# The whole down projection with tokens stationary, and a token by token tail

**Profile.** The page is one execution under the profiler, slowest core; times in us unless marked ns, Lnnn a source line. Parts: engine busy times, 40 slices in busy tenths (PEclk is TensorE's granted clock), DMA queues, the critical chain, the costliest instruction groups (busy, mean ns, idle before and its releaser), DMA issues.

```text
span 361.5 us, 6067 instructions; the slowest of 8 cores (358.6 to 361.5 us)
## 1 busy us (share of the span) xinstructions
PE 352.2 (97%) x2536; PEld 331.9 (92%) x2536; DVE 191.7 (53%) x310; ACT 125.4 (35%) x214; POOL 32.0 (9%) x49
## 2 busy tenths in 40 slices
PE   5999999999999999999999999999999999999994
PEld 5999899888889999999999888999999999998894
DVE  1771189975003479722346664142368752699543
ACT  2756785074102297110024062003223321338012
POOL 1010031070000008100300000030000000000000
PEclk9899999999999999999999999999999999999999
DMA  6999983600005699855999998999999999990801
GB/s 148 303 334 323 318 277 101 199 0 2 0 0 208 187 299 194 221 195 206 299 328 341 295 324 269 339 294 293 341 323 335 295 306 297 297 296 2 286 5 59
DMA packets 24390, 82.59 MB, mean 228 GB/s; under 512 B 4249, under 2 KB 4761, under 8 KB 23339
## 3 DMA queue, kind: packets, MB, share of 16 engines
q1 hardware_dynamic: 23067, 78.14, 68.7%
q10 hardware_dynamic: 1296, 4.06, 3.8%
HBM read 78.98 MB, written 3.21 MB: 227 GB/s over the span
## 4 chain that ended last, share of the span: by engine, by line
PE 90%; DMA 5%; ACT 2%; DVE 1%; SPq 1%; issue 0%; ACTq 0%
PE pm L1142 38%; PE pm L1153 11%; PE pm L1245 4%; PE pm L1243 4%; PE pm L1244 4%; DMA raw<-in_weights 3%; PE pm L1463 2%; PE pm L1464 2%; PE pm L1465 2%; PE pm L1382 2%; PE pm L1497 2%; PE pm L1383 2%; PE pm L1384 2%; PE pm L1164 2%; PE pm L1302 2%; PE pm L1304 2%
## 5 line engine op out<-in xcount | busy, mean ns | idle before, releaser
L1142 PE MATMUL pm<-xg,raw 128*128 128x129 f32 x832 | 93.6, 274 | 0.0
L1142 PEld LDWEIGHTS pm<-xg,raw 128*128 128x128 f32 x832 | 93.2, 191 | 0.0
L490 ACT ACTIVATE w_hi<-raw 128x1024 fp32r<-128x1024 f32 x22 | 22.7, 1054 | 49.0 <-DMA raw<-in_weights 35.2
L746 DVE TENSOR_TENSOR w_lo<-raw,w_hi 128x1024 fp32r<-128x1024 f32 x20 | 25.3, 1278 | 8.1 <-ACT w_hi L490 7.9
L1074 DVE TENSOR_TENSOR ab<-pm,rb 128x258 f32<-128x258 f32 x22 | 9.3, 425 | 30.0 <-PE pm L1142 24.8
L699 ACT ACTIVATE ab<-ab 128x129 f32<-128x129 f32 x22 | 6.8, 312 | 50.3 <-DVE ab L1074 50.3
L1142 PE MATMUL pm<-xog,raw 128*128 128x129 f32 (+1 forms) x192 | 23.2, 278 | 0.0
L1142 PEld LDWEIGHTS pm<-xog,raw 128*128 128x128 f32 x192 | 22.7, 191 | 0.0
L1243 PE MATMUL pm<-w_hi,xp_hi 128*128 128x512 f32 x56 | 21.9, 391 | 0.0
L1245 PE MATMUL pm<-w_lo,xp_hi 128*128 128x512 f32 x56 | 21.8, 389 | 0.0
L1244 PE MATMUL pm<-w_hi,xp_lo 128*128 128x512 f32 x56 | 21.8, 389 | 0.0
(11 more groups left out here) (297 smaller groups left out, 685.8 us busy)
## 6 DMA issues: line engine op xcount, KB each, us to landing
raw<-in_weights SPq DMA_DIRECT2D x117, 512.0 KB, 7.8
extra<-in_weights ACTq DMA_DIRECT2D x7, 512.0 KB, 8.6
xp<-in_x_before SPq DMA_DIRECT2D x7, 448.0 KB, 10.1
xt<-in_x_rows SPq DMA_DIRECT2D x3, 1024.0 KB, 20.5
xt<-in_x_rows SPq DMA_DIRECT2D x2, 512.0 KB, 21.2
mem<-in_mem SPq DMA_DIRECT2D x1, 1024.0 KB, 6.5
kc<-in_cache_k SPq DMA_DIRECT2D x1, 1024.0 KB, 8.1
vc<-in_cache_v SPq DMA_DIRECT2D x1, 1024.0 KB, 9.4
```

The source lines that it names most:

```text
L490: act.activation(w_hi[high(m)][:, :, :], raw[n % NSLOT][:, :, :], ACT.Copy).then_inc(hi_made, 1)
L746: dve.tensor_tensor((w_hi[4 + n % 2] if n < 4 else w_lo[n % NSLOT])[:, :, :], raw[n % NSLOT][:, :, :], w_hi[high(m)][:, :, :].bitcast(F32) ...
L1142: last = pe.matmul(out, raw[u % NSLOT][:, k, :], x[:, k, cols], start=k == 0, stop=k == KB - 1)
```

**Old kernel.**

| what | value |
|---|---|
| time, median of 3 runs | 362.56 us (361.83 to 385.0) |
| the profiled execution's own time | 363.23 us |
| its span, slowest core (7) | 361.5 us, the cores 358.6 to 361.5 us |
| mean granted TensorE clock, core 7 | 0.994 |
| TensorE matmuls (PE) | 352.2 us busy, 97% |
| TensorE weight loads (PEld, they overlap PE) | 331.9 us busy, 92% |
| VectorE (DVE) | 191.7 us, 53% |
| ScalarE (ACT) | 125.4 us, 35% |
| GpSimd (POOL) | 32.0 us, 9% |
| chain that ended last, by engine | PE 90%, DMA 5%, ACT 2%, DVE 1% |
| HBM | 78.98 MB read, 3.21 MB written |

**Computes.**

```python
D_MODEL, D_FF, EPS = 1024, 2816, 1e-6

def rmsnorm(x, g):
    return x * lax.rsqrt(jnp.mean(x * x, axis=-1, keepdims=True) + EPS) * g

    x = x + concat(A, B) @ w_out
    x = x + cross_attend(rmsnorm(x, g_cross), mem_k, mem_v, w_cq, w_co)
    a, bgate = split(rmsnorm(x, g_ffn) @ w_ffn_in, 2)
    x = x + (silu(a) * bgate) @ w_ffn_out
return rmsnorm(x, g_final)
```

**Patch.** All 1024 output features now go through the fp32r form with tokens stationary, so a down unit is again one plain block of 128 weight rows, there are 22 of them to split, and the float32 matmuls with weights stationary are gone. Eight units are fetched ahead in place of seven, and twelve are split during the ffn stage in place of eleven. Of the last ten, GpSimd makes the low parts of 13, 15, 17 and 19 and VectorE the others. The low parts of the last two go to buffers of their own. The residual is turned to token rows (eight blocks in place of six), the prompt tokens' final norm has one factor for each partition, and the sample token's sums are eight matmuls against a column of ones. The output goes out in two stores, both from SyncE.

```diff
-TM = 768
-TU = 17
-EXTRA = 7
+EXTRA = 8
 THIGH = 13
-LATE = 12
+LATE = FB - 2
 EARLY = 3
...
-
+POOL_LOW = (13, 15, 17, 19)
...
+        rb_at = spot[0]
         rb = put("rb", [P, PRE + XC])
...
+        row_ss, row_bias, row_root, sroot, xs, gs, ssqr, sq_sum = (
+            put(n, [P, w], at=c2 + 16544 + 32 * m)
+            for m, (n, w) in enumerate((("row_ss", 2), ("row_bias", 1), ("row_root", 1), ("sroot", 1), ("xs", KB), ("gs", KB), ("ssqr", KB), ("sq_sum", 1))))
+        x4t, y_all, grow, sacc = (put(n, [P, w], at=c2 + o) for n, w, o in (
+            ("x4t", D, 0), ("y_all", YW, 4096), ("grow", D, 8224), ("sacc", D, 12320)))
+        dump = put("dump", [P, D], at=b0 + 11264)
+        extra = [put(f"extra{n}", [P, KB, P], at=c0 + 4096 * n if n < 7 else rb_at) for n in range(EXTRA)]
+        extra_lo = [put(f"extra_lo{n}", [P, KB, P], F32R, at=c0 + 4096 * n if n < 7 else rb_at) for n in range(EXTRA)]
...
+            sp.wait_ge(y_half_made, 1)
+            sp.dma_start(t["y"][:, KB + W:YW], y_all[:, KB + W:YW]).then_inc(stored, 16)
             sp.wait_ge(y_made, 2)
-            sp.dma_start(t["y"][:, W:YW], y_all[:, W:YW]).then_inc(stored, 16)
+            sp.dma_start(t["y"][:, 0:KB + W], y_all[:, 0:KB + W]).then_inc(stored, 16)
...
-            def end_gain(d):
-                pool.wait_ge(x4_made, 1 if d == TB else 3)
-                pool.tensor_tensor(xg[:, d, :], xres[:, d, :], g_fin[:, d:d + 1].to_broadcast([P, NC]),
-                                   ALU.mult).then_inc(x4g_made, 1)
-
...
+            for n, j in enumerate(POOL_LOW):
+                pool.wait_ge(hi_made, len(SPLIT) + j + 1)
+                pool.wait_ge(part_added, PARTS + 2 * j + 2 - 2)
+                pool.tensor_tensor(down_low(j)[:, :, :], down_raw(j)[:, :, :], down_high(j)[:, :, :].bitcast(F32),
+                                   ALU.subtract).then_inc(pool_low, 1)
...
-                width = D if j < TU - 1 else W
-                act.activation(flat_unit(down_high(j))[:, 0:width], flat_unit(down_raw(j))[:, 0:width], ACT.Copy).then_inc(hi_made, 1)
+                act.activation(down_high(j)[:, :, :], down_raw(j)[:, :, :], ACT.Copy).then_inc(hi_made, 1)
...
-            for j in range(len(DOWN_AT), TU):
+            for j in range(len(DOWN_AT), FB):
                 down_hi(j)
-                if j == len(DOWN_AT) + 2:
-                    for n, (a, b) in enumerate(((0, W), (W, TM))):
+                if j == len(DOWN_AT) + 3:
+                    for n in range(2):
                         act.wait_ge(turned, n + 1)
-                        act.activation(x3t[:, a:b], bank[n][:, 0:b - a], ACT.Copy).then_inc(turned_made, 1)
...
+                        act.activation(x4t[:, n * W:(n + 1) * W], bank[n][:, :], ACT.Copy).then_inc(turned_made, 1)
+
+            for n in range(2):
+                cols = slice(n * W, (n + 1) * W)
                 act.wait_ge(x4t_made, n + 1)
-                act.activation(x3t[:, a:b], x4t[:, a:b], ACT.Square, accum_out=row_ss[:, n:n + 1]).then_inc(row_ss_made, 1)
...
+                act.activation(dump[:, cols], x4t[:, cols], ACT.Square, accum_out=row_ss[:, n:n + 1]).then_inc(row_ss_made, 1)
+            act.wait_ge(row_ss_made, ROW_SUMS + 2)
+            act.wait_ge(bias_made, 1)
+            step(act.activation(row_root[:, :], row_ss[:, 1:2], ACT.Ln, scale=1.0 / D, bias=row_bias[:, 0:1]))
+            act.activation(row_root[:, :], row_root[:, :], ACT.Exp, scale=-0.5).then_inc(row_root_made, 1)
+            act.wait_ge(row_root_made, 1)
+            act.wait_ge(x4t_made, 3)
+            act.activation(y_all[:, KB + W:YW], y_all[:, KB + W:YW], ACT.Copy, scale=row_root[:, 0:1]).then_inc(y_half_made, 1)
             act.wait_ge(ss4_done, 1)
-            step(act.activation(rb4[:, :], bank[4][:, 0:NC], ACT.Ln, scale=1.0 / D, bias=eps[:, 0:1]))
-            act.activation(rb4[:, :], rb4[:, :], ACT.Exp, scale=-0.5).then_inc(rb4_made, 1)
-            act.wait_ge(ss4_done, 2)
-            step(act.activation(row_root[:, :], bank[5][:, 0:1], ACT.Ln, scale=1.0 / D, bias=row_bias[:, 0:1]))
-            act.activation(row_root[:, :], row_root[:, :], ACT.Exp, scale=-0.5).then_inc(rb4_made, 1)
-            act.wait_ge(rb4_made, 2)
-            act.wait_ge(x4t_made, 3)
-            step(act.activation(y_all[:, 0:W], x4t[:, 0:W], ACT.Copy, scale=row_root[:, 0:1]))
-            act.dma_start(t["y"][:, 0:W], y_all[:, 0:W]).then_inc(stored, 16)
+            step(act.activation(sroot[:, :], bank[4][:, 0:1], ACT.Ln, scale=1.0 / D, bias=eps[:, 0:1]))
+            act.activation(sroot[:, :], sroot[:, :], ACT.Exp, scale=-0.5).then_inc(row_root_made, 1)
...
             def sample_part(j):
 
                 dve.wait_ge(*use_of(DOWN + j))
-                for k, half, at, width in UNIT_PIECES[j]:
-                    dve.wait_ge(s_made, k + 1)
-                    w = flat_unit(down_raw(j))[:, at:at + width]
-                    out = sacc[:, half * W:half * W + width]
-                    if k == 0:
-                        dve.tensor_scalar(out, w, s[:, k, OWN:NC], None, ALU.mult).then_inc(part_added, 1)
+                dve.wait_ge(s_made, j + 1)
+                if j:
+                    dve.wait_ge(part_added, added[0])
+                for half in range(2):
+                    cols = slice(half * W, (half + 1) * W)
+                    w, out = flat_unit(down_raw(j))[:, cols], sacc[:, cols]
+                    if j == 0:
+                        dve.tensor_scalar(out, w, s[:, j, OWN:NC], None, ALU.mult).then_inc(part_added, 1)
                     else:
-                        dve.wait_ge(part_added, added[0])
-                        dve.scalar_tensor_tensor(out, w, s[:, k, OWN:NC], out, ALU.mult, ALU.add).then_inc(part_added, 1)
-                    added[0] += 1
+                        dve.scalar_tensor_tensor(out, w, s[:, j, OWN:NC], out, ALU.mult, ALU.add).then_inc(part_added, 1)
+                added[0] += 2
...
-                width = D if j < TU - 1 else W
-                dve.tensor_tensor(flat_unit(down_low(j))[:, 0:width], flat_unit(down_raw(j))[:, 0:width],
-                                  flat_unit(down_high(j))[:, 0:width].bitcast(F32), ALU.subtract).then_inc(lo_made, 1)
+                dve.tensor_tensor(down_low(j)[:, :, :], down_raw(j)[:, :, :], down_high(j)[:, :, :].bitcast(F32),
+                                  ALU.subtract).then_inc(lo_made, 1)
...
-            for j in range(len(DOWN_AT), TU):
+            for j in range(len(DOWN_AT), LATE, 2):
+                sample_part(j + 1)
                 down_part(j)
...
+            for j in range(LATE, FB):
+                down_part(j)
+
+            for j in range(LATE, FB):
                 sample_part(j)
...
+            for n in range(2):
+                cols = slice(n * W, (n + 1) * W)
+                dve.wait_ge(down_done, n + 1)
+                dve.tensor_tensor(x4t[:, cols], bank[6 + n][:, :], x4t[:, cols], ALU.add).then_inc(x4t_made, 1)
             dve.wait_ge(small_in, 32)
             dve.wait_ge(x4t_made, 2)
-            dve.tensor_tensor(x4t[:, :], x4t[:, :], grow[:, :], ALU.mult).then_inc(x4t_made, 1)
...
+            dve.tensor_tensor(y_all[:, KB + W:YW], x4t[:, W:D], grow[:, W:D], ALU.mult).then_inc(x4t_made, 1)
+            dve.wait_ge(row_ss_made, ROW_SUMS + 1)
+            dve.tensor_scalar(row_bias[:, :], row_ss[:, 0:1], 1.0 / D, EPS, ALU.mult, ALU.add).then_inc(bias_made, 1)
+
+            dve.wait_ge(turned, 3)
+            step(dve.tensor_tensor(xs[:, :].unsqueeze(2), xres[:, :, OWN:NC], bank[0][:, 0:KB].unsqueeze(2), ALU.add))
+            step(dve.tensor_tensor(ssqr[:, :], xs[:, :], xs[:, :], ALU.mult))
+            dve.tensor_reduce(sq_sum[:, :], ssqr[:, :], AX_X, ALU.add).then_inc(sq_sum_made, 1)
+            step(dve.tensor_tensor(gs[:, :], xs[:, :], g_fin, ALU.mult))
+            dve.wait_ge(row_root_made, 1)
+            dve.scalar_tensor_tensor(y_all[:, KB:KB + W], x4t[:, 0:W], row_root[:, 0:1], grow[:, 0:W], ALU.mult, ALU.mult).then_inc(y_made, 1)
+            dve.wait_ge(row_root_made, 2)
+            dve.tensor_scalar(y_all[:, 0:KB], gs[:, :], sroot[:, 0:1], None, ALU.mult).then_inc(y_made, 1)
...
-                for half, (j, at), width in down_pieces(k):
-                    pe.wait_ge(lo_made, len(SPLIT) + j + 1)
-                    wh, wl = (flat_unit(w)[:, at:at + width] for w in (down_high(j), down_low(j)))
-                    out = bank[6 + half][:, 0:width]
+                if k in POOL_LOW:
+                    pe.wait_ge(pool_low, POOLED + POOL_LOW.index(k) + 1)
+                else:
+                    pe.wait_ge(lo_made, len(SPLIT) + k + 1 - sum(j < k for j in POOL_LOW))
+                for half in range(2):
+                    wh, wl = (flat_unit(w)[:, half * W:(half + 1) * W] for w in (down_high(k), down_low(k)))
+                    out = bank[6 + half][:, :]
                     pe.matmul(out, s_hi[:, k, :], wh, start=k == 0, stop=False)
```

(117 more changed lines are left out.)

**Estimate beforehand.** TensorE was taken to bound the changed stretch, gaining only 0.1 us there; the tail shrinks from 8.6 to 6.7 us, so the end comes 2.0 us earlier, at 359.5 us. Predicted time 360.5 us, range 358.9 to 363.4 us.

**After the run.** The kernel now needs 1.1% more time.

The kernel became slower: 366.81 us (median of 6, 366.10 to 387.6) beside 362.94 us of the kernel before (median of 6), a ratio of 1.011 with a 95% interval of 1.009 to 1.013. That is within 2%, but about 4 us in the direction that was not forecast.

A forecast was written before the change was run, and what follows sets the result against it.

The forecast's parts named there:

- the one on VectorE's side: Down stage from 321 us: VectorE's ten sample rows and six low parts make 22.4 us, fitting within TensorE's 31 us.
- The strongest way to the other side: Last four fetches land after 7.8 us and GpSimd, sharing memory access with VectorE, takes twice as long: about 364 us.
- the 3.2 us forecast for it: GpSimd's low part of 1024 columns in the down stage, scaled from 400 ns for 129 columns.
- late fetches: The last four weight-row fetches land after 7.8 us, where a landing in 4 us was assumed.
- TensorE's own work: Down stage: 1024 columns want 30.9 us and eight transposes 0.9 us; last down matmul ends near 352.8 us.
- The new tail: Chain behind the last matmul, from VectorE's add of 512 columns to the store: 6.7 us in place of 8.6.
- 3 to 5 us to spare: Rows 18 to 21: row 18 fetchable near 334.5 us, landing in 4 us, wanted by TensorE from 347 us on.

**Why the prediction was wrong.**

The forecast was 360.5 us, 2.0 us faster, on the ground that the tail gets shorter and nothing else on the path changes. It took 366.81 us, 1.011 of the kernel before.

**The step that failed** was the one on VectorE's side: "VectorE has ten sample rows of 1.5 us and six low parts of 1.23 us left at 321 us, 22.4 us of work within TensorE's 31 us". It added durations that had been read where GpSimd stood still, and so put at nothing what GpSimd's own share of the low parts would cost VectorE. Four GpSimd subtractions of 1024 columns run in that stretch, 2.4 us each, and while one of them ran, VectorE's two-input instruction beside it made next to no headway: four of the sample's products (the sample token's weight rows, added up on VectorE) took up to 2.96 us in place of 0.75 us, about 8.8 us in all. VectorE needed 31 us for its list, and the low part of weight row 18 was ready at 350.0 us, where TensorE had wanted it at 346.9.

**The main cause of the measured outcome** is that GpSimd's subtractions stop VectorE, which feeds TensorE. With GpSimd's four low parts given to VectorE, and nothing else changed, the kernel took 360.42 us in one execution (361.99 us for the kernel before beside it), although VectorE then had 4.9 us more to do. With four GpSimd subtractions put beside that kernel whose results nobody needs, it took 369.55 us, again in one execution; the spans of the single cores bear both out, with medians of 357.6 and 366.5 us over 20 and 22 of them. With memsets in the same places, 11.5 us of them and no reads, the cores' spans stayed where they were (355.9 to 358.9 us; 356.5 to 358.0 without). The Trainium skill, "SBUF — State Buffer", section "SBUF: two separate sides", says that VectorE and GpSimd have one pair of ports in common, that whoever starts first keeps it for the whole instruction, and that a VectorE instruction with two SBUF inputs is concerned only against a GpSimd instruction that reads SBUF; by that rule the rows are just what one expects, 2.96 us beside the subtraction and 0.75 us beside the memset.

**What it costs, in parts.** The median span of a core whose granted clock was above 0.98 is, beside that of the kernel before in the same session, 3.5 us longer as changed (363.05 and 359.55 us), 1.5 us longer when 12 matmuls that nobody needs keep TensorE busy through most of the wait (360.4 and 358.9 us), and 2.0 us shorter with no low parts on GpSimd (357.6 and 359.6 us). So of some 5.5 us in all, about 2.0 us were half clock after the wait and 3.5 us the wait itself. In the changed kernel the matmuls behind the wait of 3.28 us ran at a granted clock of 0.50 on seven of eight cores, with 0.43 us between starts and not 0.23. The Trainium skill, "TensorE: Matmul & The Clock Gate", section "What's actually happening", describes these two levels as tied to how busy the engine has lately been, and the run with the 12 added matmuls agrees: with TensorE busy the clock stayed at 1.00.

**The strongest way to the other side** that the prediction named, with 364 us, came near but turned round. It said that GpSimd shares its access to memory with VectorE and is itself slowed to twice its time. GpSimd took 2.4 us, less than the 3.2 us forecast for it, and stood only once, for 0.9 us. The engine that paid was VectorE. Its other half, late fetches, played no part: on the slowest core row 18's unit had landed by 335.6 us, 11 us before TensorE wanted it, and without GpSimd's low parts the same fetches led to no wait.

**What held.** TensorE's own work was forecast at 31.7 us from the first down matmul to the last; with GpSimd idle it ran from 318.49 to 350.18 us on one core, 31.7 us. The new tail was forecast at 6.7 us and took 6.3 us there (350.18 to 356.5 us) and 6.4 us in the changed kernel, where the old one took 8.6 us. The whole without GpSimd's part came out 1.6 us faster, where 2.0 us had been forecast for the full change. The prediction saw "3 to 5 us to spare" for the units' landing; what was left behind VectorE was thinner even with GpSimd idle: row 18's low part was done 0.4 to 1.6 us before TensorE reached that row, on one core at 342.99 us for 344.59 us.

**What to carry to other kernels.**

Moving a two-input elementwise instruction from VectorE to GpSimd need not take it off VectorE, if VectorE has two-input work on SBUF at that time: here 1.22 us were handed over and 2.2 us of standing came back, four times. Before handing over, lay the two engines' instructions side by side and count GpSimd's two-input time nearly in full (here 2.2 of 2.4 us) as lost to VectorE's two-input work beside it; the memsets tried here cost VectorE nothing. And where an engine that feeds TensorE runs late, count a possible half clock behind the wait too: after 3.3 us of waiting it added 1.4 to 2.6 us on seven cores and nothing on the eighth.

**What the runs showed of the hardware that was not expected.**

- A VectorE instruction of 0.75 us that met a GpSimd subtraction of 2.41 us at its start took 2.96 us; one of 1.22 us, met by a superfluous subtraction, took 3.44 us. Where VectorE was in the middle of its own, GpSimd was the one that stood: 3.33 us in place of 2.40.
- The record of the stopped instruction carries the standing as busy time, so VectorE shows no idle time at all. Only the spread of one form's durations (737, 746 and 2961 ns as least, median and most of the sample's products) gives it away.
- GpSimd subtracts 1024 float32 columns in 2.40 us, not the 3.2 us scaled up from 400 ns for 129 columns, and sets 1024 columns in 0.955 us.
- The same wait of 3.3 us for TensorE brought half clock on seven cores and none on core 4. From the first matmul behind it to the start of the sample sums core 4 took 5.7 us (349.59 to 355.25), core 1 took 7.2 us (349.72 to 356.92) and core 0 took 8.2 us (350.17 to 358.39). What decides it is open. With the superfluous subtractions, waits of only 2.5 us were followed by half clock too, while the slowest core of the changed kernel kept its full clock after one of 1.9 us.
